# Sliding-window attention beside a gated convolution on eight cores: value products ranked behind the next step's scores, and a list scheduler that lets tiled products follow each other

## The chip, the cores and the metric

The kernel runs on the 8 cores of one Trainium2 chip, four on each of its two dies. Each core takes 2048 tokens (a quarter of one of the two sequences) and works alone: nothing is exchanged. The metric is the device time of the slowest core, in microseconds, as the median of several executions.

Engines are named as in the profile: PE is TensorE (PEld its weight loads), DVE is VectorE, ACT is ScalarE, POOL is GpSimd, SP is SyncE.

## The reference

One decoder block, cut to what matters here:

```python
h = rms_norm(x, g_mix) * (1 + sc1) + sh1
z = h @ w_in + b_in
q, k, v, conv_b, conv_c, conv_x, gate_a, gate_c = split(z)
attn = sliding_window_sink_attention(q, k, v, sinks)   # 16 query heads of 64, 2 kv heads, window 128
conv = conv_b * causal_depthwise_conv(conv_c * conv_x, conv_w)   # 3 taps
merged = sigmoid(gate_a) * attn + sigmoid(gate_c) * conv
x = x + ga1 * (merged @ w_out)
h = rms_norm(x, g_ffn) * (1 + sc2) + sh2
x = x + ga2 * ((silu(h @ w_g) * (h @ w_u)) @ w_ffn_out)
out = rms_norm(x, g_final)
```

In the attention the scores of a block of 128 queries cover its own and the previous 128 keys. p = exp(scores) under a band mask; the denominator is the sum of p plus exp(sink); the output is (p v) / denominator. sh, sc and ga come from `silu(c) @ w_ada + b_ada`, one row per sequence.

## The kernel before

The program is a list of operations (`P.op`), each with its engine, the tiles it reads and writes, an assumed cost and a rank (`prio`, lower goes first). `schedule` makes the order in which each engine issues them: it walks through time with the assumed costs and, of the operations of one engine that are ready, takes the one with the smallest pair of rank and index (line 153). `link` then places the semaphore waits and `replay` issues the order. Each engine works its own queue strictly in this order, so an operation that waits holds back all behind it.

**Stages.** After the norm of the input come 8 chunks. Chunk c holds 128 of the 1024 channels, that is one query head of each kv head. It needs six projections of 2048 tokens (q, attention gate, conv x, conv c, conv b, conv gate). Each is a `group` of 8 products of 128x128 weights with up to 512 tokens that accumulate in one PSUM bank (line 586); groups take the banks 0 to 3 in turn by their order in the program, and a group waits until the bank's earlier content has been read by ACT or DVE. After the chunks come the output projection (`w_out`, line 909, banks 0 to 5 in turn, emptied by DVE's line 915), the second norm (`rstd_of`, `second_norm`) and the feed-forward part (lines 967 and 980).

**Attention in a chunk.** It goes in 9 steps s, in the function `attn`:

- `scores(c, s)` (line 714): keys by queries, in banks 4 and 5. The PE array is cut into two row halves, one for each head (64 rows by 128 columns). ACT takes the exponential (line 723), and DVE multiplies with the mask (line 726) into pT, of which there are three.
- `pv(c, s, o)` (line 738): the value products and the denominator (a product with ones), both from pT of this step. Here the array is cut into two column halves (128 rows by 64 columns). The first part completes block s-1, whose bank is 6 or 7; the second opens block s in the other bank. Below they are called the closing and the opening part.
- `post(c, i)`: once block i is complete, ACT adds the sink's term (line 761), DVE takes the reciprocal (line 763), multiplies the bank with it (line 764; this frees bank 6 or 7) and applies the gate (line 766), and POOL merges with the convolution (line 777).

**Convolution.** For each of four tiles of 512 tokens: conv x by ACT (line 642), times conv c by DVE (line 649, u), the first tap by ACT (line 658), the second and third by DVE (line 661), times conv b by DVE (line 669, which frees conv b's bank), times the gate by DVE (line 683, after ACT's line 681).

**The modulation rows** (`mods_rows`, line 784) are 8 further products in chunks 1 to 3, with the array cut in four column quarters, read by ACT (line 789).

In a chunk every part of the program (`step_pos`) raises the rank by 1, and a step's scores and value products carry the rank of the part behind which they stand. Every second part has a step of attention.

Of the kernel before, what the change touches and what calls it, by code (L numbers as in the profile page):

```python
# [24 lines left out]

class Op:
    __slots__ = ("eng", "fns", "deps", "cost", "prio", "dma", "nbytes", "idx", "sem", "value", "need",
                 "start", "end", "clock", "left", "users", "lat")


class Prog:
# [53 lines left out]
        segs[i:j] = new  # L85
        return out

    def op(self, eng, fns, reads=(), writes=(), cost=0.3, dma=None, nbytes=0, prio=None, after=(), lat=0.0):
        o = Op()
        o.eng, o.cost, o.dma, o.nbytes, o.lat = eng, cost, dma, nbytes, lat  # L90
        o.fns = fns if isinstance(fns, list) else [fns]
        o.idx = len(self.ops)
        o.prio = self.prio if prio is None else prio
        o.deps = {}
        o.need = False
        for iv in reads:
            for s in self._touch(*iv):
                if s[2] is not None:
                    o.deps[s[2].idx] = "raw"
                s[3].append(o)  # L100
        for iv in writes:
            for s in self._touch(*iv):
                if s[2] is not None:
                    o.deps.setdefault(s[2].idx, "waw")
                for rd in s[3]:
                    if rd is not o:
                        o.deps.setdefault(rd.idx, "war")
                s[2] = o
                s[3] = []
        for p in after:  # L110
            o.deps.setdefault(p.idx, "raw")
        if dma is not None:
            if dma in self.sem_prev:
                o.deps[self.sem_prev[dma].idx] = "raw"
            self.sem_prev[dma] = o
        o.deps.pop(o.idx, None)
        self.last[eng] = o
        self.ops.append(o)
        return o

    def schedule(self):

        ops = self.ops
        for o in ops:
            o.users = []
        for o in ops:
            o.left = len(o.deps)
            for d in o.deps:
                ops[d].users.append(o)
        ready = {e: [] for e in self.ENGS}  # L130
        for o in ops:
            if o.left == 0:
                o.start = 0.0
                ready[o.eng].append(o)
        free = {e: 0.0 for e in self.ENGS}
        dma_free = 0.0
        order = {e: [] for e in self.ENGS}
        done = 0
        while done < len(ops):
            first = None  # L140
            for e in self.ENGS:
                f = free[e]
                for o in ready[e]:
                    k = max(f, o.start)
                    if first is None or k < first[0]:
                        first = (k, e)
            e = first[1]
            lim = first[0] + (0.0 if e == "pe" else self.WINDOW)
            best = None
            for o in ready[e]:  # L150
                at = max(free[e], o.start)
                if at <= lim:
                    k = (o.prio, o.idx)
                    if best is None or k < best[0]:
                        best = (k, o, at)
            best = ((best[2],), best[1])
            t, o = best[0][0], best[1]
            e = o.eng
            ready[e].remove(o)
            order[e].append(o)  # L160
            o.start = t
            free[e] = t + o.cost
            if o.dma is not None:
                begin = max(free[e] + 1.2, dma_free)
                dma_free = begin + o.nbytes / 300e3
                o.end = dma_free + 1.0
            else:
                o.end = free[e]
            done += 1
            for u in o.users:  # L170
                kind = u.deps[o.idx]
                if u.eng == e and o.dma is None:
                    r = o.end if (e == "pe" or kind == "war") else o.end + 0.06
                else:
                    r = o.end + (0.25 if e == "pe" else 0.12)
                u.value = None
                if u.left == len(u.deps):
                    u.start = 0.0
                u.start = max(u.start, r + u.lat)
                u.left -= 1  # L180
                if u.left == 0:
                    ready[u.eng].append(u)
        self.order = order
        return order
# [105 lines left out]
def build_program():  # L290
    nc = bass.Bass("TRN2", target_bir_lowering=False)
    P = Prog()
# [65 lines left out]
    at = A_C  # L358
# [21 lines left out]
    with es:  # L380
# [5 lines left out]
        def pv_(b, n=1):  # L386
            return ("p", b, b + n)
# [60 lines left out]
        for zi in range(8):  # L448
# [12 lines left out]
             reads=[SCF.iv()], writes=[SCREP.iv()], cost=0.5)  # L461
        P.op("dve", lambda e: e.tensor_scalar(out=HB.t[:], in0=cst(O_BIN, NZ), scalar1=0.5, scalar2=None, op0=ALU.mult),
             reads=[cst_iv], writes=[HB.iv()], cost=0.2)
# [237 lines left out]
        def kbs(s):  # L701
            return [kb for kb in (2 * s - 1, 2 * s) if kb <= 15]

        def scores(c, s):
            fns = []
            ivs = []
            for x, kb in enumerate(kbs(s)):
# [4 lines left out]
                for hd in range(2):  # L712
# [1 line left out]
                    fns.append(lambda e, x=x, kb=kb, lo=lo, hi=hi, q0=q0, hd=hd, r0=r0: e.matmul(  # L714
                        bank(4 + hd)[:, x * 256 + lo:x * 256 + hi], lhsT=KT.t[r0:r0 + 64, (kb + 1) * 128:(kb + 2) * 128],
                        rhs=QT.t[r0:r0 + 64, q0:q0 + hi - lo], start=True, stop=True, skip_group_check=True, tile_position=(r0, 0)))
            P.op("pe", fns, reads=ivs, writes=[pv_(4, 2)], cost=0.17 + 0.11 * len(kbs(s)))
            c0 = 128 if s == 0 else 0
            c1 = 128 if s == 8 else 512
            o = (ptn[0] % 3) * 1024  # L720
# [10 lines left out]
        def pv(c, s, o):  # L731
            def part(kb, bk, c0, w, p0, start):
                out = []
                for den in (0, 256):
                    for hd in range(2):
                        r0 = hd * 64
                        lhs = ONESB.t[:, 0:64] if den else VS[(kb + 1) * 128 + r0, (kb + 1) * 128 + r0 + 64]
                        out.append(lambda e, hd=hd, r0=r0, lhs=lhs, den=den: e.matmul(  # L738
                            bank(bk)[r0:r0 + 64, den + c0:den + c0 + w], lhsT=lhs, rhs=PT[o + hd * 512 + p0, o + hd * 512 + p0 + w],
                            start=(start and den == 0), stop=False, skip_group_check=True, tile_position=(0, r0)))  # L740
                return out

            def ivs(kb):
                return [VS.iv((kb + 1) * 128, (kb + 2) * 128), ONESB.iv(), PT.iv(o, o + 1024)]

            if s > 0:
                P.op("pe", part(2 * s - 1, 6 + (s - 1) % 2, 128, 128, 0, False), reads=ivs(2 * s - 1), writes=[pv_(6 + (s - 1) % 2)], cost=0.25)
                post(c, s - 1)
            if s < 8:
                bk = 6 + s % 2  # L750
                P.op("pe", part(2 * s - 1, bk, 0, 128, 128, True) + part(2 * s, bk, 0, 256, 256, False),
                     reads=ivs(2 * s - 1) + ivs(2 * s), writes=[pv_(bk)], cost=0.6)

        def post(c, i):
            b = 6 + i % 2
# [72 lines left out]

        def attn(c, s):
            o = scores(c, s)  # L830
            pv(c, s, o)

        for c in range(8):
            conv_done.clear()
# [358 lines left out]
```

How the kernel before makes its waits and increments, by code:

```python
    def replay(self, eng, engine, sems):  # L245
        for o in self.order[eng]:
            for s, v in self.waits[o.idx].items():
                engine.wait_ge(sems[s], v)
            ins = None
            for fn in o.fns:
                ins = fn(engine)
            if o.dma is not None:
                ins.then_inc(sems[o.dma], 16)
            elif o.need:
                ins.then_inc(sems[eng], 1)
# [848 lines left out]
        @block.sync  # L1104
        def _(eng):
            P.replay("sp", eng, sems)
            for i in range(8):
                eng.wait_ge(sems[f"d_o{i}"], P.dma_cnt[f"d_o{i}"])
```

## Time and profile before

| | |
|---|---|
| time, median of 3 runs (lowest, highest) | 1039.27 us (1039.09, 1039.4) |
| profiled execution, its own time | 1038.8 us |
| its span (core 4, the slowest) | 1037.1 us |
| spans of the eight cores | 1032.3, 1032.0, 1032.4, 1032.1, 1037.1, 1031.4, 1030.9, 1036.4 us |
| PE busy, core 4 | 969.0 us, 93% |
| DVE busy | 578.2 us, 56% |
| ACT busy | 387.7 us, 37% |
| POOL busy | 208.1 us, 20% |

All rows are of core 4 unless they name another core. A row of the timeline merges equal instructions that follow each other: start, duration up to the last one's end, engine, line, operation, tiles, shapes, count, and in brackets the idle time before it with what ended it. Neighbouring products overlap in the rows, since a product's row reaches until its result is out of the array; what one costs is therefore the distance from its start to the next start. Chunk 6 starts at 408 us and chunk 7 at 459 us (the first scores of each), the feed-forward part begins at about 543 us.

### The profile page before, as it was taken

The page shows a single profiled execution, that of the slowest core. Times are in us where ns is not written, and L with a number is a line of the kernel's source. Part 1 is how long each engine was busy: PE and PEld are TensorE (multiplying, and loading weights), DVE is VectorE, ACT ScalarE, POOL GpSimd, SP SyncE. Part 2 cuts the span into 40 slices and gives each one's busy share as a digit, 9 for nine tenths or more (in the row PEclk, how much of TensorE's full clock was granted, in tenths as well). Part 3 has the DMA queues.
Part 4 walks back from the last instruction along what each step waited for, and adds up shares of the span by engine and source line. Part 5 has one row for each costly group of instructions (what it writes and reads, how often), then busy time and mean ns, then how long its engine had stood idle before and what let it go on. Part 6 is the DMA issues. An engine that isn't in the chain of part 4 may idle for free.

```text
span 1037.1 us, 15487 instructions; the slowest of 8 cores (1030.9 to 1037.1 us)
## 1 busy us (share of the span) xinstructions
PE 969.0 (93%) x5578; PEld 451.0 (43%) x5578; DVE 578.2 (56%) x823; ACT 387.7 (37%) x596; POOL 208.1 (20%) x282
## 2 busy tenths in 40 slices
PE   0599999999999999999989999999999999999993
PEld 0454444444444444444434444444444444444443
DVE  0447868685869786868876512244212243253656
ACT  3466545454545454545357611100111100234233
POOL 3000213132121211113554210000100001113213
PEclk9999999999999999999989999999999999999997
DMA  9970563665362533123702352200522203020222
GB/s 205 192 206 1 82 103 40 105 104 82 53 130 86 122 115 48 22 41 51 123 10 32 51 82 41 40 1 1 92 41 41 41 1 57 15 82 1 82 82 82
DMA packets 44650, 72.25 MB, mean 70 GB/s; under 512 B 19600, under 2 KB 21904, under 8 KB 42528
## 3 DMA queue, kind: packets, MB, share of 16 engines
q0 software_dynamic: 21600, 45.36, 27.7%
q1 hardware_dynamic: 22976, 25.91, 8.0%
q8 instruction: 46, 0.75, 0.3%
q14 instruction: 28, 0.23, 0.1%
HBM read 108.15 MB, written 8.45 MB: 112 GB/s over the span
## 4 chain that ended last, share of the span: by engine, by line
PE 80%; DVE 8%; DMA 4%; issue 3%; ACT 3%; POOL 1%; DVEq 0%; ACTq 0%; POOLq 0%
PE psum L967 29%; PE psum L586 27%; PE psum L980 14%; PE psum L909 5%; DMA wadaB<-w_ada_l 4%; DVE rden L763 3%; PE psum L738 3%; PE psum L714 1%; DVE cv L661 1%; DVE nrm L764 1%; DVE pT L726 1%; PE psum L469 1%; DVE cv L669 1%; DVE nrm L766 0%; DVE u L649 0%
## 5 line engine op out<-in xcount | busy, mean ns | idle before, releaser
L586 PE MATMUL psum<-h,ws 128*128 128x512 bf16 (+1 forms) x1744 | 370.0, 364 | 5.1 <-ACT kT L597 1.4
L967 PE MATMUL psum<-h,fws 128*128 128x512 bf16 x1408 | 307.1, 380 | 0.0
L586 PEld LDWEIGHTS psum<-h,ws 128*128 128x128 bf16 x1744 | 160.1, 98 | 182.0 <-issue 29.5
L967 PEld LDWEIGHTS psum<-h,fws 128*128 128x128 bf16 x1408 | 138.1, 98 | 169.1 <-issue 5.1
L975 DVE TENSOR_TENSOR mg<-psum,sg 128x512 bf16<-128x512 f32 x88 | 60.7, 690 | 198.6 <-PE psum L967 193.7
L972 ACT ACTIVATE sg<-psum 128x512 bf16<-128x512 f32 x88 | 52.4, 596 | 308.6 <-PE psum L967 300.0
L980 PE MATMUL psum<-mg,fwo 128*128 128x512 bf16 (+1 forms) x760 | 153.1, 363 | 1.0 <-DVE mg L975 1.0
L763 DVE RECIPROCAL rden<-rden 128x256 f32<-128x256 f32 x64 | 111.9, 1749 | 12.0 <-ACT rden L761 11.3
L987 DVE SCALAR_TENSOR_TENSOR xres<-psum,modc,xres 128x512 f32<-128x512 f32 (+1 forms) x104 | 73.8, 710 | 78.2 <-PE psum L980 78.2
L777 POOL TENSOR_TENSOR mg<-nrm,cv 128x256 bf16<-128x256 f32 x64 | 53.7, 840 | 296.6 <-DVE nrm L766 154.1
L980 PEld LDWEIGHTS psum<-mg,fwo 128*128 128x128 bf16 x760 | 74.3, 98 | 79.2 <-issue 1.5
L901 POOL TENSOR_TENSOR acc<-acc,sq 128x512 f32<-128x512 f32 (+1 forms) x58 | 69.0, 1191 | 128.2 <-ACT sq L899 123.6
L723 ACT ACTIVATE pT<-psum 128x1024 bf16<-128x1024 f32 (+2 forms) x72 | 66.7, 926 | 42.1 <-PE psum L714 42.1
L909 PE MATMUL psum<-mg,ws 128*128 128x512 bf16 x256 | 58.5, 387 | 4.1 <-DVE xres L915 3.0
L954 POOL DMA_DIRECT2D fws<-w_fi_l x44 | 23.5, 535 | 173.6 <-PE psum L967 171.9
L726 DVE TENSOR_TENSOR pT<-pT,mask 128x1024 bf16<-128x1024 bf16 (+2 forms) x72 | 46.4, 651 | 10.3 <-ACT pT L723 9.5
L661 DVE SCALAR_TENSOR_TENSOR cv<-u,cst,cv 128x512 f32<-128x512 f32 x64 | 48.5, 757 | 6.6 <-ACT cv L658 3.5
L899 ACT ACTIVATE sq<-xres 128x512 f32<-128x512 f32 (+1 forms) x63 | 36.5, 582 | 40.4 <-DVE xres L987 21.0
L761 ACT ACTIVATE rden<-psum,esink 128x256 f32<-128x256 f32 x64 | 30.0, 472 | 53.4 <-PE psum L738 53.1
L649 DVE SCALAR_TENSOR_TENSOR u<-psum,cst,cx 128x410 f32<-128x410 f32 x40 | 25.7, 641 | 39.2 <-PE psum L586 35.9
L516 PE MATMUL psum<-ident,xn 128*128 128x128 bf16 x128 | 10.9, 253 | 33.7 <-ACT xnH L503 31.5
L909 PEld LDWEIGHTS psum<-mg,ws 128*128 128x128 bf16 x256 | 24.8, 99 | 36.0 <-issue 8.4
(92 smaller groups left out, 708.1 us busy)
## 6 DMA issues: line engine op xcount, KB each, us to landing
ws<-w_in_l POOLq DMA_DIRECT2D x50, 256.0 KB, 5.3
fws<-w_fi_l POOLq DMA_DIRECT2D x44, 256.0 KB, 4.7
wadaB<-w_ada_l POOLq DMA_DIRECT2D x20, 512.0 KB, 6.8
xres<-xtok SPq DMA_DIRECT2D x8, 1024.0 KB, 10.3
xres<-xt SPq DMA_DIRECT2D x8, 1024.0 KB, 6.4
out<-xres SPq DMA_DIRECT2D x12, 512.0 KB, 2.7
fwo<-w_fo_l POOLq DMA_DIRECT2D x22, 256.0 KB, 6.4
wadaA<-w_ada_l POOLq DMA_DIRECT2D x4, 512.0 KB, 23.5
```

Source lines behind the costliest of these rows:

```text
L586: P.op("pe", [lambda e, k=k: e.matmul(bank(b)[:, 0:n], lhsT=WS[s * 1024 + k * 128, s * 1024 + (k + 1) * 128], rhs=hk(k, col, n), start=(k ...
L661: P.op("dve", lambda e, tap=tap: e.scalar_tensor_tensor(out=CV[a, a + 512], in0=U[a + tap, a + tap + 512], scalar=cst(O_CONV + 8 * tap + c ...
L723: P.op("act", lambda e: e.activation(out=p3[:, :, c0:c1], in_=sc2[:, :, c0:c1], func=AF.Exp, scale=0.125), reads=[pv_(4, 2)], writes=[PT.i ...
L726: P.op("dve", lambda e: e.tensor_tensor(out=p3[:, :, c0:c1], in0=p3[:, :, c0:c1], in1=m0.rearrange("p (o q) -> p o q", o=1).to_broadcast([ ...
L763: P.op("dve", lambda e: e.reciprocal(out=rd, in_=rd), reads=[riv], writes=[riv], cost=1.75)
L777: P.op("pool", lambda e: e.tensor_tensor(out=MG[m0, m0 + 256], in0=NR[no, no + 256], in1=CV[a, a + 256], op=ALU.add), reads=[NR.iv(no, no ...
L901: P.op(addeng, lambda e: e.tensor_tensor(out=ACC[acc, acc + n], in0=ACC[acc, acc + n], in1=SQ[o, o + n], op=ALU.add), reads=[ACC.iv(acc, a ...
L909: P.op("pe", [lambda e, c=c: e.matmul(bank(b), lhsT=WS[s * 1024 + c * 128, s * 1024 + (c + 1) * 128], rhs=MG[c * 2048 + tt * 512, c * 2048 ...
L967: P.op("pe", [lambda e, k=k, w=w, wo=wo, b=b: e.matmul(bank(b), lhsT=w[wo + k * 128, wo + (k + 1) * 128], rhs=hk(k, 128 + tt * 512, 512), ...
L975: P.op("dve", lambda e: e.tensor_tensor(out=MG[m0, m0 + 512], in0=bank(bs[1]), in1=SG[o, o + 512], op=ALU.mult), reads=[pv_(bs[1]), SG.iv( ...
L980: P.op("pe", [lambda e, jl=jl: e.matmul(bank(b)[:, 0:n], lhsT=FO[jl * 1024 + co * 128, jl * 1024 + (co + 1) * 128], rhs=MG[jl * 2048 + tt ...
L987: P.op("dve", lambda e: e.scalar_tensor_tensor(out=X[a0, a1], in0=bank(b)[:, 0:n], scalar=MODC[40 + co, 41 + co], in1=X[a0, a1], op0=ALU.m ...
```

## The change

From the second chunk on (c > 0) the value products of a step get a rank 1.9 higher than its scores, where they had the same rank. Since steps stand two parts apart, a step's value products now rank just ahead of the scores of the next step. And operations have a mark `tiled` (scores and value products carry it, the modulation rows don't): when the last operation given to PE was tiled, tiled ones that are ready count as if their rank were 3 lower. No instruction is added or removed; the numbers of products, of DMAs and of operations on each engine stay.

```diff
@@ schedule @@
         order = {e: [] for e in self.ENGS}
+        tiled = False
         done = 0
...
                 at = max(free[e], o.start)
                 if at <= lim:
-                    k = (o.prio, o.idx)
+                    k = (o.prio - (3.0 if tiled and o.tiled else 0.0), o.idx)
                     if best is None or k < best[0]:
                         best = (k, o, at)
...
             e = o.eng
+            if e == "pe":
+                tiled = o.tiled
             ready[e].remove(o)
@@ scores, pv: each of the three P.op("pe", ...) calls @@
-            P.op("pe", fns, reads=ivs, writes=[pv_(4, 2)], cost=0.17 + 0.11 * len(kbs(s)))
+            P.op("pe", fns, reads=ivs, writes=[pv_(4, 2)], cost=0.17 + 0.11 * len(kbs(s)), tiled=True)
...
@@ attn @@
         def attn(c, s):
             o = scores(c, s)
+
+            at = P.prio
+            if c:
+                P.prio = at + 1.9
             pv(c, s, o)
+            P.prio = at
```

The orders that come out differ on all engines but SP. **First place: PE in chunk 6**, from the value products of step 3 to the scores of step 5 (pT,vS with 64x128 is half of a part, qT,kT are scores, h,ws are projection groups, 8 products each). Before:

```order
L738 MATMUL psum<-pT,vS 64x128 x2
L738 MATMUL psum<-pT,onesb 64x128 x2
L586 MATMUL psum<-h,ws 128x512 x8
L714 MATMUL psum<-qT,kT 128x256 x4
L586 MATMUL psum<-h,ws 128x410 x8
L738 MATMUL psum<-pT,vS 64x128 x2
L738 MATMUL psum<-pT,onesb 64x128 x2
L738 MATMUL psum<-pT,vS 64x256 x2
L738 MATMUL psum<-pT,onesb 64x256 x2
L586 MATMUL psum<-h,ws 128x410 x8
L714 MATMUL psum<-qT,kT 128x256 x4
L586 MATMUL psum<-h,ws 128x512 x16
```

PE at the same place, with the change:

```order
L741 MATMUL psum<-pT,vS 64x128 x2
L741 MATMUL psum<-pT,onesb 64x128 x2
L717 MATMUL psum<-qT,kT 128x256 x4
L589 MATMUL psum<-h,ws 128x512 x8
L589 MATMUL psum<-h,ws 128x410 x8
L741 MATMUL psum<-pT,vS 64x128 x2
L741 MATMUL psum<-pT,onesb 64x128 x2
L741 MATMUL psum<-pT,vS 64x256 x2
L741 MATMUL psum<-pT,onesb 64x256 x2
L717 MATMUL psum<-qT,kT 128x256 x4
L589 MATMUL psum<-h,ws 128x410 x8
L589 MATMUL psum<-h,ws 128x512 x16
```

Two scores that stood alone between projection groups now stand right behind value products.

**Second place: DVE at the end of chunk 7** (pT the masks of steps 7 and 8, rden and nrm the blocks 5 and 6, cv the last convolution tile: taps from u, conv b from psum, gate from tg). Before:

```order
L726 TENSOR_TENSOR pT<-pT,mask 128x1024
L763 RECIPROCAL rden<-rden 128x256
L764 TENSOR_TENSOR nrm<-psum,rden 128x256
L766 SCALAR_TENSOR_TENSOR nrm<-ta,nrm 128x256
L763 RECIPROCAL rden<-rden 128x256
L764 TENSOR_TENSOR nrm<-psum,rden 128x256
L766 SCALAR_TENSOR_TENSOR nrm<-ta,nrm 128x256
L661 SCALAR_TENSOR_TENSOR cv<-u,cst,cv 128x512 x2
L669 SCALAR_TENSOR_TENSOR cv<-psum,cst,cv 128x512
L683 SCALAR_TENSOR_TENSOR cv<-tg,cv 128x512
L726 TENSOR_TENSOR pT<-pT,mask 128x2x128
```

DVE at the same place, with the change:

```order
L729 TENSOR_TENSOR pT<-pT,mask 128x1024
L664 SCALAR_TENSOR_TENSOR cv<-u,cst,cv 128x512
L766 RECIPROCAL rden<-rden 128x256
L767 TENSOR_TENSOR nrm<-psum,rden 128x256
L769 SCALAR_TENSOR_TENSOR nrm<-ta,nrm 128x256
L664 SCALAR_TENSOR_TENSOR cv<-u,cst,cv 128x512
L672 SCALAR_TENSOR_TENSOR cv<-psum,cst,cv 128x512
L766 RECIPROCAL rden<-rden 128x256
L767 TENSOR_TENSOR nrm<-psum,rden 128x256
L769 SCALAR_TENSOR_TENSOR nrm<-ta,nrm 128x256
L686 SCALAR_TENSOR_TENSOR cv<-tg,cv 128x512
L729 TENSOR_TENSOR pT<-pT,mask 128x2x128
```

The same operations; the tap stands ahead of the first reciprocal, and the product with conv b ahead of the second.

**Third place: DVE in the second norm** (the big reciprocal L474 of token tiles 0 and 1, h the scaled input of the feed-forward part, xres the output projections that are read out of their banks). Before:

```order
L474 RECIPROCAL psum<-rs 128x512
L915 SCALAR_TENSOR_TENSOR xres<-psum,ga_88,xres 128x512
L927 TENSOR_TENSOR h<-xres,psum 128x512 x8
L915 SCALAR_TENSOR_TENSOR xres<-psum,ga_88,xres 128x512
L474 RECIPROCAL psum<-rs 128x512
L915 SCALAR_TENSOR_TENSOR xres<-psum,ga_88,xres 128x512 x7
```

DVE at the same place, with the change:

```order
L477 RECIPROCAL psum<-rs 128x512
L923 SCALAR_TENSOR_TENSOR xres<-psum,ga_88,xres 128x512
L935 TENSOR_TENSOR h<-xres,psum 128x512 x8
L923 SCALAR_TENSOR_TENSOR xres<-psum,ga_88,xres 128x512 x2
L477 RECIPROCAL psum<-rs 128x512
L923 SCALAR_TENSOR_TENSOR xres<-psum,ga_88,xres 128x512 x6
```

Two projections instead of one are read out ahead of the second big reciprocal.

## Rows read from the trace of the kernel before

**Rows 1.** Spans and mean granted PE clock of the cores.

```profile
core 0: 1032.3 us, clock 0.986
...
core 4: 1037.1 us, clock 0.990
```

**Rows 2.** Page, chain that ended last: share of the span by engine.

```profile
PE 80%; DVE 8%; DMA 4%; issue 3%; ACT 3%; POOL 1%; DVEq 0%; ACTq 0%; POOLq 0%
```

**Rows 3.** Timeline of PE in chunk 6, around one step.

```profile
432.03 0.28 PE L738 MATMUL psum<-pT,vS 128*64 128x256 bf16 x2
432.14 0.28 PE L738 MATMUL psum<-pT,onesb 128*64 128x256 bf16 x2
432.35 0.39 PE L714 MATMUL psum<-qT,kT 64*128 64x256 bf16 x4
432.67 0.25 PE L738 MATMUL psum<-pT,vS 128*64 128x128 bf16 x2
432.75 0.22 PE L738 MATMUL psum<-pT,onesb 128*64 128x128 bf16 x2
432.90 2.95 PE L586 MATMUL psum<-h,ws 128*128 128x410 bf16 x16
```

**Rows 4.** Timeline of PE from the output projection to the feed-forward part.

```profile
503.15 1.89 PE L909 MATMUL psum<-mg,ws 128*128 128x512 bf16 x8 [1.04 <-DVE cv L669]
504.96 0.25 PE L738 MATMUL psum<-pT,vS 128*64 128x128 bf16 x2
...
505.20 15.71 PE L909 MATMUL psum<-mg,ws 128*128 128x512 bf16 x72
520.75 1.02 PE L469 MATMUL psum<-acc,onesf 128*128 128x512 f32 x2
...
532.83 3.67 PE L909 MATMUL psum<-mg,ws 128*128 128x512 bf16 x16
539.52 3.57 PE L909 MATMUL psum<-mg,ws 128*128 128x512 bf16 x8 [3.02 <-DVE xres L915]
542.89 2.34 PE L967 MATMUL psum<-h,fws 128*128 128x512 bf16 x5
```

**Rows 5.** Waits of PE, 143 to 306 us: us in total, times, longest.

```profile
PE psum L738 <- DVE nrm L764: 1.9, 3, 0.9
...
PE psum L586 <- DVE cv L669: 1.1, 3, 0.7
```

**Rows 6.** Waits of PE, 306 to 500 us.

```profile
PE psum L738 <- DVE pT L726: 0.6, 3, 0.2
PE psum L586 <- DVE cv L669: 0.2, 1, 0.2
```

**Rows 7.** Timeline of DVE in chunk 6.

```profile
422.01 0.75 DVE L661 SCALAR_TENSOR_TENSOR cv<-u,cst,cv 128x512 f32<-128x512 f32 x1 [0.34 <-ACT cv L658]
...
448.96 1.61 DVE L661 SCALAR_TENSOR_TENSOR cv<-u,cst,cv 128x512 f32<-128x512 f32 x2
...
452.14 0.29 DVE L726 TENSOR_TENSOR pT<-pT,mask 128x256 bf16<-128x256 bf16 x1
```

**Rows 8.** Timeline of PE in chunk 6, the last closing part.

```profile
452.58 0.25 PE L738 MATMUL psum<-pT,vS 128*64 128x128 bf16 x2
```

**Rows 9.** Timeline of DVE from 500 to 545 us.

```profile
502.14 0.75 DVE L669 SCALAR_TENSOR_TENSOR cv<-psum,cst,cv 128x512 f32<-128x512 f32 x1
...
535.43 3.36 DVE L474 RECIPROCAL psum<-rs 128x512 f32<-128x512 f32 x1 [0.96 <-ACT rs L472]
```

**Rows 10.** Timeline of ACT from 519 to 540 us.

```profile
534.67 0.66 ACT L472 ACTIVATE rs<-psum,eps 128x512 f32<-128x512 f32 x1
```

**Rows 11.** Timeline of PE on core 0, the same place as the end of rows 4.

```profile
537.63 1.89 PE L909 MATMUL psum<-mg,ws 128*128 128x512 bf16 x8 [3.02 <-DVE xres L915]
539.36 5.99 PE L967 MATMUL psum<-h,fws 128*128 128x512 bf16 x26
```

**Rows 12.** Busy time, 530 to 550 us, core 4: engines, then PE clock, DMA.

```profile
530.00:550.00 20.00, 16.98 (x64) 6.78 (x63) 15.56 (x22) 13.61 (x21) 8.89 (x7) 0.83 0.05 9
```

More of the change, by code:

```diff
@@ L27 @@
     __slots__ = ("eng", "fns", "deps", "cost", "prio", "dma", "nbytes", "idx", "sem", "value", "need",
-                 "start", "end", "clock", "left", "users", "lat")
+                 "start", "end", "clock", "left", "users", "lat", "tiled")
 class Prog:
@@ L86, in _touch, with op @@
         return out
-    def op(self, eng, fns, reads=(), writes=(), cost=0.3, dma=None, nbytes=0, prio=None, after=(), lat=0.0):
+    def op(self, eng, fns, reads=(), writes=(), cost=0.3, dma=None, nbytes=0, prio=None, after=(), lat=0.0, tiled=False):
         o = Op()
-        o.eng, o.cost, o.dma, o.nbytes, o.lat = eng, cost, dma, nbytes, lat
+        o.eng, o.cost, o.dma, o.nbytes, o.lat, o.tiled = eng, cost, dma, nbytes, lat, tiled
         o.fns = fns if isinstance(fns, list) else [fns]
@@ L746, in pv @@
             if s > 0:
-                P.op("pe", part(2 * s - 1, 6 + (s - 1) % 2, 128, 128, 0, False), reads=ivs(2 * s - 1), writes=[pv_(6 + (s - 1) % 2)], cost=0.25)
+                P.op("pe", part(2 * s - 1, 6 + (s - 1) % 2, 128, 128, 0, False), reads=ivs(2 * s - 1), writes=[pv_(6 + (s - 1) % 2)], cost=0.25, tiled=True)
                 post(c, s - 1)
@@ L751, in pv @@
                 P.op("pe", part(2 * s - 1, bk, 0, 128, 128, True) + part(2 * s, bk, 0, 256, 256, False),
-                     reads=ivs(2 * s - 1) + ivs(2 * s), writes=[pv_(bk)], cost=0.6)
+                     reads=ivs(2 * s - 1) + ivs(2 * s), writes=[pv_(bk)], cost=0.6, tiled=True)
         def post(c, i):
```

## The prediction

> **What bounds the kernel now.** I read the spans of the cores first. Core 4 sets the time with 1037.1 us, core 0 needs 1032.3 us for the same program [rows 1]. The execution itself took 1038.8 us, 1.7 us more than the span; the median of the runs is 1039.27 us. My sum is made against 1038.8 and then put on the median, 0.5 us higher.
>
> The chain that ended last is 80% PE and 8% DVE [rows 2]. So a microsecond taken off PE counts, as long as DVE doesn't hold PE at the next meeting. The second view is the timeline of PE: where does PE lose time although it is busy? Two kinds of loss are seen.
>
> *Switches of the array.* The 72 equal products from 505.20 to 520.75 us take 0.216 us each, so a group of 8 takes 1.73 us. From the start of a group at 503.15 to the value product at 504.96 it is 1.81 us, 0.08 to 0.09 more [rows 4]. Inside the value products a pair with 256 columns takes 0.11 us (432.03 to 432.14), but the same pair takes 0.21 us when scores follow (432.14 to 432.35). The four scores, two such pairs, take 0.32 us instead of 0.22 when value products follow (432.35 to 432.67). Back to a projection group it is 0.15 us after a pair with 128 columns, which by half the columns needs 0.055 us (432.75 to 432.90) [rows 3]. Each change between whole array, row halves and column halves costs some 0.10 us, and the change from value products to scores costs as much as that to a projection.
>
> *Waits.* From 143 to 306 us (chunks 1 to 3) PE waits 1.9 us for DVE's line 764, which frees banks 6 and 7, and 1.1 us for its line 669, which frees conv b's bank [rows 5]. From 306 to 500 us it is 0.6 and 0.2 us [rows 6]: chunks 4 to 6 are nearly full. Then come two long ones: 1.04 us at 503.15 and 3.02 us at 539.52 us [rows 4].
>
> **The clock.** Core 4 has a granted clock of 0.83 between 530 and 550 us [rows 12]. That is half clock (1.2 GHz) for a third of the stretch, and 20 x 0.17 = 3.4 us of lost PE time. In the rows, the group behind the 3.02 us wait takes 3.37 us up to the next (539.52 to 542.89) [rows 4]; on core 0, behind the same wait of 3.02 us, it takes 1.73 us (537.63 to 539.36) [rows 11]. So this wait is at the edge: of two cores that wait equally long, one loses its full clock. The slowest core is one that does.
>
> **The change part by part.** No instruction is added; only places in the queues move.
>
> *1. Switches.* Counted in the two orders, from one kind of array use to the next: 279 before, 258 after, 21 fewer. By chunk 0 to 7: 7, 2, 3, 0, 3, 2, 2 and 2. At 0.10 us each this is 2.1 us if PE alone set the pace.
>
> The runs of tiled products between projection groups fall from 119 to 96. Were value products and scores one kind, 46 ends of runs would go, 4.6 us. The rows say otherwise (0.21 against 0.11 us), and so does the Trainium skill: TensorEngine Tiling (Array Packing), section Key Properties, has it that changing the tiling mode, not just the tile, drains TensorE. The trace agrees. By the scheduler's own view of "tiled" the sum would be 2.5 us larger.
>
> *2. What DVE lets through in chunks 5 and 6.* At the end of chunk 6 the mask of step 8 ends at 452.14 + 0.29 = 452.43 us [rows 7] and the closing part that reads it starts at 452.58 us [rows 8]. DVE and PE arrive there together, with the handover of 0.15 us and nothing to spare. So PE can only gain what DVE's queue gains too. That queue is reordered: the tap goes ahead of the reciprocal, conv b ahead of the second one. Two taps in a row take 1.61 us up to the end and 1.71 us up to the next start (448.96 to 450.67) [rows 7], 0.2 more than two times 0.75; apart, this pipeline gap vanishes, about 0.2 us in each of three tiles. Against it the tap now may wait for ACT's first tap, as at 422.01 us, 0.34 us [rows 7], at the last tile, with the reciprocal behind it. And block 3's reciprocal is 0.6 us later, behind a tap of 0.75 us, which the opening part of step 5 feels. Followed through the chunk, I get 0.15 us gained in each of chunks 5 and 6 (bounds 0 and 0.45: the two switches plus the wait of 0.2 to 0.25 us for conv b's bank). Chunk 4 has 3 switches and the same wait: 0.3 us.
>
> *3. Chunks 1 to 3.* The waits for line 669 should go, since DVE now does it one reciprocal (1.75 us in its queue) earlier: 1.1 us [rows 5]. The wait for line 764 in chunk 1 (0.45 of the 1.9 us) is filled, since scores and the second modulation product now stand ahead of it; the others keep their distance. With 5 switches (0.5 us) this is 2.05 us; I take 2.0, bounds 0.5 and 3.5.
>
> *4. Chunk 0.* 7 switches, 0.7 us, but DVE and PE also meet without slack at its end: 0.5 us, bounds 0 and 1.0. The rank of its value products is not changed, only the tie to tiled ones works.
>
> *5. The end of chunk 7.* The group at 503.15 us waits 1.04 us, for DVE's line 669 that starts at 502.14 us [rows 4, 9]. With the change this operation stands ahead of one reciprocal and its two followers, 2.8 us of queue, and behind one tap's wait: it ends near 499.6 us. PE has one group fewer ahead of its waiting group and arrives near 500.1 us: no wait. Of the 1.35 us gained up to the closing part of step 8, about 0.3 is lost again, since the first line 915 now lags. PE is 1.05 us earlier when the long run of products starts at 505.20 us. Two switches are in this.
>
> *6. The long wait.* Before, one line 915 stands ahead of DVE's second big reciprocal (535.43 us, 3.36 us [rows 9]) and PE runs out of banks: two groups from 532.83 us are through at 536.33, and the third starts only at 539.52 us [rows 4]. After, two stand ahead of it. The third group can start at once and ends at 538.06 us; now the first feed-forward group waits. On the other side ACT puts its line 472 (534.67 us [rows 10]) behind all eight h operations instead of seven, 0.7 us later, and the reciprocal with it: that group starts at 540.2 us. Without a loss of clock it started at 539.52 + 1.73 = 541.25. So 1.05 us are gained here, and the earlier start of POOL's and DVE's chain by some 1.4 us comes on top: 2.5 us for parts 5 and 6 together, with bounds 1.0 and 3.2. What is left of the wait is about 2.0 us.
>
> *7. The clock behind it.* A wait of 3.02 us took the clock on core 4 and spared it on core 0. With 2.0 us I take it that no core loses it: 3.4 us more on the slowest core. Lower bound 0.
>
> What hides DVE's rearrangement is PE's work in the chunk, 0.15 us from gone. Weight loads are no issue: the order of POOL's DMA issues hardly moves, and PE never waits for one in rows 5 and 6.
>
> Sum: chunk 0 0.5, chunks 1 to 3 2.0, chunk 4 0.3, chunks 5 and 6 0.3, end of chunk 7 and long wait 2.5: 5.6 us. With the clock 3.4: 9.0 us. 1038.8 - 9.0 = 1029.8, on the median's scale **1030.3 us**.
>
> **The rivals.**
>
> *A. The clock still falls on some core.* The remaining wait is larger than 2.0 us, or lies unluckily. For it: six cores of eight kept the clock at 3.02 us, so what decides is not the length alone. Against it: it becomes a third shorter. Time: 1039.3 - 5.6 = 1033.7 us. Chance 0.2.
>
> *B. DVE takes it all.* PE saves switches, and waits for masks instead: rows 7 and 8 show no slack. The end of chunk 7 stays too, since DVE sets it. Then part of the switches is left, 0 to 2.1 us: 1037.2 to 1039.3 us, with the chunk's conv b waits gone perhaps 1036. Chance 0.15, half of it inside 0.2%.
>
> *C. Slower: the tap ahead of the reciprocal.* In tiles 2 and 3 of a chunk the tap now stands ahead of a reciprocal and may wait for ACT, whose first tap waits for DVE's u. This holds the reciprocal, line 764 and so bank 6 or 7. I counted 0.3 us once in a chunk. At 14 places (7 chunks, 2 tiles) a further 0.4 us each eats the 5.6 us of the other parts, if the clock still falls; with 0.6 us the kernel is at 1039.3 - 5.6 + 8.4 = 1042 us. Against it: the wait in the rows is 0.34 us, and ACT is idle most of the time. Chance 0.05.
>
> *D. More than I count.* All waits of rows 5 and 6 go, with full switches: 3.5 us more, 1027 us. Chance 0.08.
>
> **How the numbers follow.** My forecast (1028 to 1032.5 us) has 0.52, A 0.2, B 0.15, C 0.05, D 0.08. The range of 8 in 10 leaves out C, B's slower part and most of D: 1027.8 to 1036.5 us. A difference under 0.2%, 2.1 us, can't be told from no change here. Faster: forecast, A, D and half of B, 0.87; same 0.08; slower 0.05.
>
> **What the profile after would show.** Right: the clock at 1.00 between 530 and 550 us on all cores; no wait for line 672 (669 before) on PE; chunk 6 about 0.15 us shorter from its first scores to those of chunk 7 (408 to 459 us before); a wait of 2 us for line 923 ahead of the first feed-forward group (975) instead of an output projection. Value product to scores still 0.21 us. Wrong: if chunk 6 is shorter by less than 0.05 us or longer, part 2 fails; if the clock of the slowest core is still 0.83 in that stretch, part 7; if PE waits more than 1 us for DVE's masks or line 767 in each chunk, it is C.

## The result and the profile after

The changed kernel takes 1034.62 us (median of six runs, 1033.98 to 1035.19), the kernel before 1038.15 us in the runs beside it (six, 1037.09 to 1039.40). The ratio is 0.9966, interval 0.9956 to 0.9976: 3.5 us faster, where 1030.3 us and 9 us were predicted. The direction is right, the size less than half. Here and below only undisturbed executions count; in others the cores of one die ran at a lower clock, whatever the kernel.

Spans and mean granted clock of the changed kernel's cores, to be held against [rows 1]:

```profile
core 0: 1032.6 us, clock 0.985
...
core 3: 1030.9 us, clock 0.988
core 4: 1033.0 us, clock 0.984
```

The stretch from 530 to 550 us on core 4, where [rows 12] had 0.83 (PE, PEld, DVE, ACT, POOL, then PE clock, DMA share, GB/s):

```profile
530.00:550.00 20.00, 17.78 (x73) 7.28 (x72) 16.02 (x22) 15.01 (x24) 8.89 (x7) 0.91 0.01 2
```

The clock was to be 1.00 here on all cores. It still falls, for half as long, and on six cores; cores 3 and 7 keep it. PE's timeline of core 4 from the output projection on, the lines that answer to [rows 4]:

```profile
503.10 15.70 PE L917 MATMUL psum<-mg,ws 128*128 128x512 bf16 x72 [0.35 <-DMA ws<-w_out_l]
518.64 1.02 PE L472 MATMUL psum<-acc,onesf 128*128 128x512 f32 x2
...
530.71 5.61 PE L917 MATMUL psum<-mg,ws 128*128 128x512 bf16 x24
538.44 6.81 PE L975 MATMUL psum<-h,fws 128*128 128x512 bf16 x23 [2.11 <-DVE xres L923]
```

The wait of 1.04 us is gone. Three output groups instead of two pass ahead of the second reciprocal, and the first feed-forward group now waits 2.11 us for a read-out (line 923). The half clock starts at 539.0 us and lasts 3.4 us. In the kernel before it started at 538.5 us and lasted 6.8 us, of which 1.0 us lay inside the wait that ended at 539.52 us.

PE in chunk 6, first the scores that open the chunk, then a step in its middle, then the scores that open chunk 7:

```profile
407.31 0.34 PE L717 MATMUL psum<-qT,kT 64*128 64x128 bf16 x4
...
410.70 0.28 PE L741 MATMUL psum<-pT,onesb 128*64 128x256 bf16 x2
410.91 0.39 PE L717 MATMUL psum<-qT,kT 64*128 64x256 bf16 x4
...
434.99 0.25 PE L741 MATMUL psum<-pT,vS 128*64 128x128 bf16 x2 [0.16 <-DVE nrm L767]
...
458.09 0.34 PE L717 MATMUL psum<-qT,kT 64*128 64x128 bf16 x4
```

The chunk takes 458.09 - 407.31 = 50.78 us. A value product still needs 0.21 us when scores follow. For all chunks I took the distance from a chunk's first exponential (the first operation of line 726, before 723) to the next one's; it repeats to 0.03 us between cores, except where the clock falls, in chunk 2 of the kernel before (39.35 to 39.47 us) and in the stretch of chunk 7 (to 0.06 us). In us:

| kernel, core | chunk 0 | 1 | 2 | 3 | 4 | 5 | 6 | 7 up to the first feed-forward product | from there to the end |
|---|---|---|---|---|---|---|---|---|---|
| before, 4 (clock falls) | 67.08 | 52.94 | 39.37 | 69.83 | 50.95 | 51.18 | 51.18 | 83.30 | 494.17 |
| before, 0 (it holds) | 67.08 | 52.94 | 39.44 | 69.83 | 50.95 | 51.18 | 51.18 | 81.63 | 492.94 |
| after, 4 (falls) | 67.85 | 52.71 | 38.11 | 69.30 | 51.58 | 50.78 | 50.78 | 79.90 | 494.61 |
| after, 3 (holds) | 67.85 | 52.71 | 38.10 | 69.29 | 51.58 | 50.78 | 50.78 | 79.91 | 492.92 |

PE's waits in chunk 0 of the changed kernel (76 to 145 us, core 4), by what ended them: us in total, times, longest:

```profile
PE psum L741 <- DVE pT L729: 0.9, 3, 0.4
PE psum L589 <- ACT tg L684: 0.5, 1, 0.5
PE psum L612 <- ACT vT L607: 0.3, 1, 0.3
PE psum L589 <- DVE cv L672: 0.2, 1, 0.2
```

The kernel before has the second and third of them there and neither of the others.

### The profile page after: what moved, and what is told of

Read it like the earlier page. It is cut to its first block, busy times and chain, and to the rows that moved or that the text cites. A ratio compares the mean times of both kernels' runs of the same rounds, so it can differ in the third digit from the quotient of the medians.

```text
span 1033.0 us, 15495 instructions; the slowest of 8 cores (1030.9 to 1033.0 us)
## 1 busy us (share of the span) xinstructions
PE 965.2 (93%) x5578; PEld 452.0 (44%) x5578; DVE 575.9 (56%) x823; ACT 387.5 (38%) x596; POOL 214.8 (21%) x282
## 4 chain that ended last, share of the span: by engine, by line
PE 74%; DVE 12%; DMA 5%; issue 4%; ACT 3%; POOL 1%; DVEq 0%; ACTq 0%; POOLq 0%
PE psum L975 30%; PE psum L589 21%; PE psum L988 14%; DVE rden L766 5%; PE psum L917 4%; DMA wadaB<-w_ada_l 4%; PE psum L741 2%; DVE cv L664 2%; DVE pT L729 1%; DMA ws<-w_out_l 1%; DVE nrm L767 1%; PE psum L717 1%; ACT cv L661 1%; DVE u L652 1%; PE psum L472 1%
## 5 line engine op out<-in xcount | busy, mean ns | idle before, releaser
L589 PE MATMUL psum<-h,ws 128*128 128x512 bf16 (+1 forms) x1744 | 365.9, 364 | 4.3 <-DVE cv L672 2.0
L780 POOL TENSOR_TENSOR mg<-nrm,cv 128x256 bf16<-128x256 f32 x64 | 61.0, 953 | 290.2 <-DVE nrm L769 174.4
L741 PE MATMUL psum<-pT,vS 128*64 128x128 bf16 (+1 forms) x384 | 37.0, 246 | 4.6 <-DVE pT L729 2.8
```

Source lines behind the costliest of these rows:

```text
L589: P.op("pe", [lambda e, k=k: e.matmul(bank(b)[:, 0:n], lhsT=WS[s * 1024 + k * 128, s * 1024 + (k + 1) * 128], rhs=hk(k, col, n), start=(k ...
L780: P.op("pool", lambda e: e.tensor_tensor(out=MG[m0, m0 + 256], in0=NR[no, no + 256], in1=CV[a, a + 256], op=ALU.add), reads=[NR.iv(no, no ...
```

## The experiments

The changed parts were taken apart first: rank and bonus alone, then the orders of PE and of the other engines. Then I worked on the wait in front of the feed-forward part. In what was expected, "2.27 us" is this wait counted from start to start above the pace of the products, where the row has 2.11; "1.41 us" is the row's 1.25 counted so; and "70.6 us" for chunk 0 is counted from its first scores instead of its first exponential.

Times of different runs come from different sets of executions and, in part, chips: the kernel before took 1038.2, 1037.1 and 1037.0 us (means) in three of them. So ratios, each with its own interval, and lengths of stages are compared safely; differences of times between runs are uncertain by about 1 us.

**The rank alone.** The bonus for tiled operations is zero.

```diff
-                    k = (o.prio - (3.0 if tiled and o.tiled else 0.0), o.idx)
+                    k = (o.prio - (0.0 if tiled and o.tiled else 0.0), o.idx)
```

> The rank of the value products alone, without the bonus for tiled ones. Counted in the order, the array switches 287 times (before 279, changed kernel 258), chunk 0 is as before, and DVE has conv b ahead of the second reciprocal as in the changed kernel. Theory 1 (waits: what the change gave comes from DVE's order, and the bonus cost as much in chunk 0, which became 0.8 us longer, as it gave): at most 1 us from the changed kernel, 3 to 4.5 us faster than before; chunk 0 back at 70.6 us. Theory 2 (switches at 0.10 us are the gain): 8 more than before, so 0.8 us slower than before, less the shorter wait ahead of the feed-forward part, 0 to 2 us faster than before at most.

Measured: 1033.77 us, ratio 0.9964 (0.9945 to 0.9983), as the whole change, and this with 287 changes of the array's use, 29 more than the changed kernel and 8 more than the kernel before. Chunks 5 and 6 take 50.78 us, the same to 0.01 us, with 35 changes in each where the changed kernel has 33. Two cores of this run, behind the same wait (first core 5, whose clock is 1.00 from 530 to 550 us, then core 4 with 0.91):

```profile
535.15 10.09 PE L975 MATMUL psum<-h,fws 128*128 128x512 bf16 x46 [2.12 <-DVE xres L923]
```

```profile
536.96 8.32 PE L975 MATMUL psum<-h,fws 128*128 128x512 bf16 x30 [2.11 <-DVE xres L923]
```

Seven of eight cores fell. So the gain comes from the rank, and a wait of 2.1 us is still one behind which most cores lose the clock. The bonus is not nothing, its parts cancel: held against this run, the changed kernel is 0.77 us longer in chunk 0 and 0.53 us in chunk 4 (51.58 against 51.05), and 1.12 us shorter in chunks 1 to 3 (160.12 against 161.24).

**The bonus alone.** Value products keep the rank of their scores.

```diff
-                P.prio = at + 1.9
+                P.prio = at + 0.0
```

> The bonus for tiled products alone, ranks as before. The array switches 241 times, 38 fewer than before and 17 fewer than in the changed kernel, but DVE keeps conv b behind both reciprocals, and the last output projection waits for it as before. Theory 1 (waits): the waits of PE for conv b's bank stay or grow, masks come late because scores follow value products at once; between 1 us faster and 2 us slower than before. Theory 2 (switches): 38 x 0.10 = 3.8 us faster than before, faster than the changed kernel.

Measured: 1036.57 us, ratio 0.9994 (0.9982 to 1.0005), no difference that can be told. It has the fewest changes of use, 241, 29 in each late chunk, and yet these chunks take 52.1 to 52.2 us, one more than before. PE's waits on core 3 from 385 to 490 us:

```profile
PE psum L741 <- DVE pT L729: 1.6, 4, 0.5
PE psum L589 <- DVE cv L672: 0.8, 2, 0.4
```

The masks and conv b take back 1.2 us a chunk. What saved the total is the end: the first feed-forward group waits 1.50 to 1.51 us on six cores (core 4 in the first line), 1.25 us on core 3 (the second line) and 0.42 us on core 7, and no core's clock falls.

```profile
541.41 3.83 PE L975 MATMUL psum<-h,fws 128*128 128x512 bf16 x17 [1.50 <-DVE xres L923]
```

```profile
542.02 3.18 PE L975 MATMUL psum<-h,fws 128*128 128x512 bf16 x14 [1.25 <-DVE xres L923]
```

**PE's order of before, the other engines' order of after.** The program is scheduled once by the old rules and once by the new ones, and PE's list is taken from the first.

```diff
+        old = P.schedule(False)
+        for o in raised:
+            o.prio += 1.9
+        new = P.schedule(True)
+        P.order = {e: (new if e in ("dve", "act", "pool", "sp") else old)[e] for e in P.ENGS}
```

> PE keeps the order of before (279 switches), all other engines have the order of the changed kernel. Theory 1: DVE's part of the gain alone: no PE wait for conv b's bank in chunks 1 to 7, the 1.04 us at the end of chunk 7 mostly gone; 1 to 3 us faster than before. Theory 2: no switch is saved, so within 0.5 us of before. If PE waits for masks or value products in many steps because two orders don't match, it is slower than before and tells little; the chunk lengths then show where.

Measured: 1071.66 us, ratio 1.0325 (1.0283 to 1.0368). As a total it tells nothing of the change: in the early chunks the two orders don't fit together, as PE's waits of core 3 from 75 to 375 us show:

```profile
PE psum L741 <- DVE pT L729: 13.3, 6, 5.5
PE psum L741 <- DVE nrm L767: 4.2, 5, 1.7
```

But chunk 6 takes 50.79 us and the stretch behind it 79.79 us, as after the change, with PE's old order and its 35 changes of use. Chunk 5 is 51.20 us by the exponentials, as before the change; yet from PE's own first scores to those of chunk 6 it is 50.78 us, since from chunk 6 on the exponential comes 0.86 us behind them instead of 0.44. So the 0.40 us of each of these chunks comes from DVE, ACT and POOL, not from PE's new order. Behind a wait of 2.17 to 2.18 us in front of the feed-forward part the clock fell on four of eight cores.

**Three read-outs ahead of the second reciprocal.** The changed kernel, and on DVE three operations of line 923 are put ahead of the second 512-wide reciprocal.

```diff
+        q = P.order["dve"]
+        for o in XR[18:21]:
+            q.remove(o)
+            q.insert(q.index(RSD[1]), o)
```

> The changed kernel with three more output projections (numbers 18 to 20 of 32) read out ahead of DVE's second big reciprocal, nothing else. The wait of 2.27 us ahead of the first feed-forward group should go. Theory A (the fall of the clock behind it hangs on this wait): the granted clock is 1.00 from 530 to 550 us on all cores; 2.3 us of wait and 1.7 us of clock, 3 to 4 us faster than the changed kernel. Theory B (the clock falls there for another reason, or the wait moves to h of the next token tile): 0 to 2.3 us faster.

Measured: 1029.97 us (1029.05 to 1030.12), ratio 0.9929 (0.9908 to 0.9950). The wait is gone, and the granted clock holds on every core in this stretch. The feed-forward part starts behind the last output group:

```profile
530.48 3.61 PE L920 MATMUL psum<-mg,ws 128*128 128x512 bf16 x16 [0.19 <-DVE xres L926]
533.93 11.39 PE L980 MATMUL psum<-h,fws 128*128 128x512 bf16 x52
```

Its chunk 7 takes 77.6 us up to the first feed-forward product (79.9 after the change), and 492.9 us follow (494.6). 2.3 us of wait and 1.7 us of clock are 4.0 of the 4.65 us gained on 1034.62; the rest is in when the first chunk starts and in the fixed part around the span. (On cores 1 and 7 a wait of 1.15 us for output weights makes the stretch of chunk 7 0.5 us longer.)

**One read-out only.** The same with `XR[18:19]`.

> The changed kernel, with one read-out of the output projection (the tile of token block 2, channel block 2) moved ahead of VectorE's second 512-wide reciprocal of the norm behind the attention; nothing else differs. In the changed kernel TensorE waits 2.27 us at 538.4 for a read-out that stands behind that reciprocal, and on six of eight cores the granted clock is at half for 3.4 us right behind it. Theory A (the length of this one wait decides whether the clock falls): one accumulator comes free earlier, one group of 0.9 us moves in, the wait that is left is about 1.3 us, below the 1.41 us behind which no core's clock fell in the kernel with the bonus alone; so no core falls, the wait is shorter by about 0.9 us, and the time is 1034.6 - 0.9 - 1.7 = 1032.0 us (1031.4 to 1032.6). Theory B (the clock answers to all that TensorE leaves idle in the last 30 us, and not to this one wait): about half of the cores still fall, and the time is 1033.7 us, from the shorter wait alone.

Measured: 1030.38 us (1029.68 to 1030.82), ratio 0.9935 (0.9923 to 0.9947). More than either theory gave: one bank is enough to let the first feed-forward group start, and by the time it is through, the reciprocal nearly is.

```profile
534.44 1.89 PE L980 MATMUL psum<-h,fws 128*128 128x512 bf16 x8
536.71 8.58 PE L980 MATMUL psum<-h,fws 128*128 128x512 bf16 x39 [0.39 <-DVE xres L926]
```

No core's clock falls behind what is left of the wait, 0.38 to 0.60 us. That the wait is what matters stands; my 1.3 us for what is left of it was wrong, since the group that moves in takes 1.73 us and not 0.9.

**The read-outs in the kernel before.** The change is left out, four operations of line 915 stand ahead of the reciprocal (`XR[17:21]`).

> The kernel before, with four read-outs of the output projection moved ahead of VectorE's second 512-wide reciprocal; the attention is untouched. It prices the long wait and the clock without the change. Theory A (the wait of 3.02 us is all that makes the clock fall, and its length is worth itself): the wait goes, the clock holds on all cores, the stretch from the first feed-forward product to the end is 492.9 us on every core; against the 1037.1 us of the slowest profiled core that is 3.0 us of wait and up to 3.4 us of clock, against a core that did not fall 3.0 us alone: time 1031.5 us (1030.5 to 1033.5). Theory B (the read-outs only move the wait to the groups behind, since VectorE has the same work to do before them): the stretch ahead of the first feed-forward product stays at 81.6 us, and the time is 1036 to 1038 us.

Measured: 1031.69 us (1031.22 to 1032.07), ratio 0.9949 (0.9936 to 0.9961). The chunks are those of the kernel before to 0.02 us, the stretch of chunk 7 shrinks from 81.63 to 78.47 us, and the clock holds everywhere (core 4):

```profile
532.13 5.41 PE L912 MATMUL psum<-mg,ws 128*128 128x512 bf16 x24
537.37 7.93 PE L972 MATMUL psum<-h,fws 128*128 128x512 bf16 x36
```

Held against the kernel before in executions beside it, this edit alone gains 5.3 us, and the whole change 3.5 us (1031.69 against 1034.62 us is 2.9, from different sets). And beside the run with three read-outs (1029.97 us) it shows what the change is worth once the long wait and the clock are out of it: 1.7 us by the times, 2.2 us by the stages of core 4.

**The tap behind the reciprocal again.** Three read-outs as above; in chunks 5 to 7, in the last two of the four tiles, DVE's second tap is moved back behind the reciprocal and its products and ACT's first tap behind the sink's term, as in the kernel before. Of the edit:

```diff
+            if q.index(tap1) < q.index(rcp):
+                q.remove(tap1)
+                q.insert(q.index(nr2) + 1, tap1)
...
```

> The changed kernel with three read-outs moved ahead of the second reciprocal (as in the run that took the wait away, 1029.97 us), and one more edit: in chunks 5 to 7, on VectorE, the second convolution tap of a tile stands behind the reciprocal and the two products of the attention tile as it does in the kernel before, and on ScalarE the first tap behind the row sum's copy. Theory A (in the changed kernel the steady chunk of 50.78 us is held by VectorE, which waits 0.33 us for the first tap three times a chunk and is otherwise never idle): these waits go or shrink, and chunks 5 and 6 become 50.4 to 50.6 us each; time 1029.2 us. Theory B (the chunk is held by TensorE and its row of products, 0.33 us on VectorE lie beside it): chunks stay at 50.78 us within 0.03, or grow, because the reciprocal stands nearer to the tap that the second convolution waits for.

Measured: 1029.83 us, ratio 0.9934 (0.9921 to 0.9947), no different from 1029.97. Chunks 5 and 6 take 50.83 us, 0.05 more. DVE's waits of 0.33 us for the first tap go from three a chunk to one, and nothing is gained: they lay beside PE's work. (Nor is DVE otherwise never idle, as I had written: from 385 to 485 us it waits 8.6 us for the banks of line 652.)

**The bonus in chunks 1 to 3 only.** The rank everywhere, three read-outs.

```diff
-..., tiled=True)
+..., tiled=c in (1, 2, 3))
```

> The raised rank of the value products everywhere from the second chunk on, the bonus for tiled operations in chunks 1 to 3 alone, and three read-outs moved ahead of the second reciprocal. Theory A (the parts of the change add up by chunk: the bonus costs 0.76 us in chunk 0 and 0.52 us in chunk 4, and gains 1.1 us in chunks 1 to 3, nothing in 5 and 6): chunk 0 is 67.1 us, chunks 1 to 3 together 160.1 us, chunk 4 51.1 us, and the time is 1029.97 - 1.3 = 1028.7 us. Theory B (the chunks do not add up, since the order in chunk 1 rests on what chunk 0 leaves behind, and that of chunk 4 on chunk 3): chunks 1 to 3 together lose again what chunk 0 gives, 161 us or more, and the time is within 0.4 us of 1030.0.

Measured: 1028.46 us (1028.08 to 1029.24), ratio 0.9918 (0.9905 to 0.9931), the fastest of all. Chunk 0 is back at 67.09 us; chunks 1 to 3 keep 52.72, 38.12 and 69.30; chunk 4 takes 51.25, between 51.05 (rank alone) and 51.58. The parts add up by chunk nearly as expected; by the stages of core 4 the run is 1.0 us shorter than the one with three read-outs. PE's waits in chunk 0 (core 4) are those of the kernel before:

```profile
PE psum L589 <- ACT tg L684: 0.5, 1, 0.5
PE psum L612 <- ACT vT L607: 0.3, 1, 0.3
```

## Why the prediction was right or wrong

The sum in the predicted parts, in us gained on core 4. Measured is the difference between the rows of the table above; for part 5 and 6 it is core 0 before against core 3 after (81.63 + 492.94 less 79.91 + 492.92), for the clock what core 4 loses against these, before and after.

| part | predicted | measured |
|---|---|---|
| chunk 0 | +0.5 | -0.77 |
| chunks 1 to 3 | +2.0 | +2.02 |
| chunk 4 | +0.3 | -0.63 |
| chunks 5 and 6 | +0.3 | +0.80 |
| end of chunk 7, long wait | +2.5 | +1.74 |
| clock | +3.4 | 2.90 - 1.68 = +1.22 |
| start of the first chunk | 0 | -0.36 |
| sum | 9.0 | 4.0 |

The rows add up to the difference of the two spans (1037.06 and 1033.04 us).

**The step that failed most is part 7**: "With 2.0 us I take it that no core loses it: 3.4 us more on the slowest core." The wait that is left has the predicted place and nearly the predicted length (2.11 us), but six of eight cores fell behind it, seven of eight with the rank alone. Rival A, chance 0.2, is what happened. I had read the edge from cores at 3.02 us, and had nothing below it. The runs put it lower: of 24 cores behind waits of 1.97 to 2.18 us (after the change, rank alone, PE's order of before) 17 fell, of 16 behind 0.38 to 1.51 us (bonus alone, one read-out) none. The size had a second fault: 20 x 0.17 = 3.4 us counts half clock while PE stands still anyway. Of the 6.8 us at half clock 1.0 us lay in the wait, and the fall cost 2.90 us.

**Part 1, the switches.** The price holds; in the late chunks the worth doesn't. In chunk 6 the pairs of starts around each change carry 0.09 to 0.10 us above the pace in every kernel, and a change from value products to scores costs 0.10 as well (0.21 against 0.11 us, 410.70 to 410.91). By this the trace agrees with the Trainium skill (TensorEngine Tiling (Array Packing), Key Properties: a change of tiling mode drains the array). But the two changes saved in a chunk gain nothing. With the rank alone the view shows no wait of PE between 357 and 500 us, and 35 changes. The changed kernel has 33 and waits for line 767 instead: the change at 434.99 us takes 0.33 us above the pace where it takes 0.22 with the rank alone, and one from scores to value products takes 0.20 instead of 0.09. The two waits eat what the two changes saved, and both chunks are 50.78 us. This is rival B's mechanism, with chunks 5 and 6 as its place. In chunks 1 to 3 it is otherwise: there the bonus takes out 14 changes (113 with the rank alone, 99 with both), PE's waits hardly grow (4.0 to 4.2 us), and 1.12 us are gained. That is near the price, but the places of the modulation rows differ too, and no run parts the two.

**Part 2** named what holds these chunks, DVE's queue, but mis-sized what the new queue gives: 0.15 us each, measured 0.40. It is all of conv b's wait (0.25 us) and of the mask's above a change (0.15), as the run with PE's old order shows. In DVE's timeline of chunk 6 each of three tiles has this pattern:

```profile
431.83 0.75 DVE L664 SCALAR_TENSOR_TENSOR cv<-u,cst,cv 128x512 f32<-128x512 f32 x1 [0.33 <-ACT cv L661]
432.50 1.74 DVE L766 RECIPROCAL rden<-rden 128x256 f32<-128x256 f32 x1
...
435.30 0.74 DVE L664 SCALAR_TENSOR_TENSOR cv<-u,cst,cv 128x512 f32<-128x512 f32 x1
436.15 0.75 DVE L672 SCALAR_TENSOR_TENSOR cv<-psum,cst,cv 128x512 f32<-128x512 f32 x1
436.82 1.74 DVE L766 RECIPROCAL rden<-rden 128x256 f32<-128x256 f32 x1
```

Line 672 now stands ahead of the second reciprocal and frees its bank in time. Line 664 waits for ACT three times, not once: rival C's wait is there, and putting the tap back gained nothing, so it lies beside PE's work. For chunk 4 the same step is wrong in sign. The bonus draws the closing value products ahead of a projection group, and PE meets DVE's mask (core 4):

```profile
318.82 0.25 PE L741 MATMUL psum<-pT,vS 128*64 128x128 bf16 x2 [0.40 <-DVE pT L729]
...
319.38 0.39 PE L717 MATMUL psum<-qT,kT 64*128 64x256 bf16 x4
319.97 0.25 PE L741 MATMUL psum<-pT,vS 128*64 128x128 bf16 x2 [0.20 <-DVE pT L729]
```

In the kernel before a projection group starts at 320.01 us, ahead of the same products, and there is no such wait; without the bonus in this chunk both waits are gone, too. The rest of the loss is conv b's bank, 0.4 us in two waits here, 0.2 us in one before.

**Part 3** came out at its sum, not by its parts. It said the waits for line 669 should go; one of them is longer now than the three before together. PE's waits on core 4 from 143 to 306 us:

```profile
PE psum L589 <- DVE cv L672: 1.5, 2, 1.2
PE psum L741 <- DVE pT L729: 1.3, 3, 0.7
PE psum L741 <- DVE nrm L767: 1.0, 2, 0.6
```

In exchange the waits for line 767 are 0.9 us shorter than for 764 in [rows 5], those for ACT's modulation rows, 1.2 us before, are gone, and those for masks grow from 0.6 to 1.3 us. All waits of the view go from 5.1 to 4.2 us, and the five changes are 0.5 us. 0.6 us of the 2.0 are left; half of it could be that there are two waits fewer (9 for 11), since the long wait costs 0.16 us more from start to start than its row has (2.27 and 2.11). No run shows the rest. That this met my sum is luck.

**Part 4** failed in sign. The bonus pulls value products right behind scores, ahead of the projection groups that covered exponential and mask: 0.9 us of waits for masks. With no bonus in chunk 0 they are gone, and the chunk is at 67.09 us.

**Parts 5 and 6.** The 1.04 us wait went, and the long run of products starts 1.04 us earlier in its chunk (45.61 us behind the chunk's start at 459.59 before, 44.57 behind 458.53 after), as predicted, with a new wait of 0.35 us for output weights ahead of it that I had not seen. (Core 2 waits 0.76 us there and most cores less than 0.3; the stretch of chunk 7 is 79.9 us on all, so this wait costs nothing.) The third output group came through as predicted. Mis-sized is "the earlier start of POOL's and DVE's chain by some 1.4 us". POOL's timeline of the changed kernel on core 4:

```profile
505.86 1.26 POOL L909 TENSOR_TENSOR acc<-acc,sq 128x512 f32<-128x512 f32 x1 [0.20 <-POOL acc L909]
507.94 0.57 POOL L962 DMA_DIRECT2D fws<-w_fi_l  x1 [0.82 <-DVE nrm L769]
508.53 0.74 POOL L780 TENSOR_TENSOR mg<-nrm,cv 128x256 bf16<-128x256 f32 x1
509.81 0.57 POOL L962 DMA_DIRECT2D fws<-w_fi_l  x1 [0.54 <-ACT sq L907]
```

POOL's sums of squares start 2.6 us earlier on the clock than before (504.40 against 507.03), 1.6 earlier in the chunk. But then POOL waits 0.82 us for the last attention tile, and the first 512-wide reciprocal comes only 0.8 us earlier in the chunk (523.18 against 525.08, less 1.06 for the chunk). That is 0.6 of the missing 0.76 us. DVE brings the tile only 0.4 us earlier in the chunk than before. Its reciprocal stands behind three read-outs, as it did before; but the last product of the tile takes 1.08 us here, and this row alone, where the 63 others of line 769 take 0.42 to 0.43:

```profile
506.32 1.08 DVE L769 SCALAR_TENSOR_TENSOR nrm<-ta,nrm 128x256 f32<-128x256 f32 x1
```

The last one is as long (1.06 to 1.13 us) on every core of the runs whose engines other than PE follow the raised rank, and 0.42 to 0.43 us on every core of those without it (before, bonus alone, read-outs in the kernel before). At 0.43 us it would end at 506.75 us, ahead of POOL's addition beside it (505.86 to 507.12), and most of POOL's wait would not be there. This cause is read from the rows; no run takes it away, and why the operation takes longer stays open.

What stays open is why a fall took six cores after the change (seven with the rank alone, four with PE's order of before) and two before, and lasted 3.4 us there and 6.8 us here. The runs show both outcomes behind waits equal to 0.01 us in one execution, and I have no row that tells them apart. The moment differs: behind waits of 2.0 to 2.2 us the half clock starts between 0.05 us ahead of the wait's end and 0.92 us behind it, and with the waits of 3.02 us 1.0 us ahead of the end.

## What to carry to other kernels

Price a wait in front of a long row of products together with the granted clock behind it: here 2 to 3 us of wait cost up to 2.9 us more. One read-out moved ahead of one long operation took the clock's fall and most of the wait away, and four of them in the kernel before gained more (5.3 us) than the whole reordering (3.5 us). Count array changes only as an upper bound; before you subtract them, look whether the product behind the saved change meets its data, because an order that packs like with like takes away the work that covered an exponential and a mask. And give such a bonus by stage, from lengths of stages measured one by one: it gained 1.1 us in chunks 1 to 3, cost 0.77 us in chunk 0 and 0.3 to 0.5 us in chunk 4, and did nothing in chunks 5 and 6.

## What the runs showed that I had not expected

Falls of the granted clock came in two lengths behind such waits, 3.4 and 6.8 us, and cores that ran the same program with the same wait differed (1.00 and 0.91 behind 2.12 and 2.11 us). None fell behind waits of up to 1.51 us at this place. One operation of DVE, the same as 63 others, took 1.08 us instead of 0.43, and only in the kernels where the rank had moved its place. A kernel with the fewest array changes (241) had the longest late chunks (52.2 us), and the one with the most (287) was among those with the shortest (50.78 us).
